# Expert down product and scatter on the whole of TensorE's array instead of on its halves

**Profiler page.** One profiled execution on the slowest core, in us unless ns is written; L12 is line 12 of the kernel. 1 busy time (PEld: TensorE's weight loads), 2 busy tenths in 40 slices (PEclk: granted clock), 3 DMA queues, 4 the chain that ended last, 5 costly groups with the idle time before them and its releaser, 6 DMA issues.

```text
span 810.9 us, 12423 instructions
## 1 busy us (share of the span) xinstructions
PE 769.2 (95%) x4448; PEld 587.8 (72%) x4448; DVE 529.9 (65%) x665; ACT 438.4 (54%) x599; POOL 131.9 (16%) x93
## 2 busy tenths in 40 slices
PE   6999999999999999899999999897999999999994
PEld 4887764989999999579899998574555555555552
DVE  3234434556566666653635466587899999999994
ACT  2143444444445445446354434636777777777773
POOL 0000001053223432400300000011112111121110
PEclk9999999999999999999999999788999999999998
DMA  9931222345455454414424545117999999999981
GB/s 354 422 135 53 104 103 104 105 156 208 163 200 181 181 198 166 155 53 157 156 105 156 181 183 198 62 57 289 335 396 413 399 398 412 395 403 407 396 357 54
DMA packets 25237, 181.47 MB, mean 224 GB/s; under 512 B 2800, under 2 KB 3056, under 8 KB 3568
## 3 DMA queue, kind: packets, MB, share of 16 engines
q1 hardware_dynamic: 25200, 180.97, 58.5%
HBM read 179.91 MB, written 1.05 MB: 223 GB/s over the span
## 4 chain that ended last, share of the span: by engine, by line
PE 80%; DVE 7%; ACT 5%; issue 5%; POOL 1%; DMA 1%; DVEq 0%; ACTq 0%; SPq 0%; POOLq 0%
PE psum L845 37%; PE psum L1064 9%; PE psum L1078 7%; PE psum L1087 4%; PE psum L514 4%; PE psum L541 4%; PE psum L639 3%; PE psum L549 2%; ACT weighted L1530 2%; DVE arena L2205 2%; PE psum L598 1%; ACT expert_w_high L444 1%; DVE ffn_w_low L449 1%; PE psum L1070 1%; DVE arena L1895 1%
## 5 line engine op out<-in xcount | busy, mean ns | idle before, releaser
L449 DVE TENSOR_TENSOR ffn_w_low<-ring,ffn_w_high 128x2048 fp32r<-128x2048 f32 x57 | 135.8, 2383 | 119.7 <-ACT ffn_w_high L444 119.6
L444 ACT ACTIVATE ffn_w_high<-ring 128x2048 fp32r<-128x2048 f32 x57 | 109.3, 1918 | 145.5 <-PE psum L845 145.3
L845 PE MATMUL psum<-ht_high,ffn_w_high 128*128 128x256 f32 x576 | 163.9, 285 | 2.3 <-DVE ht_low L1879 1.3
L845 PE MATMUL psum<-ht_high,ffn_w_low 128*128 128x256 f32 x576 | 163.1, 283 | 0.0
L845 PE MATMUL psum<-ht_low,ffn_w_high 128*128 128x256 f32 x576 | 163.1, 283 | 0.0
L449 DVE TENSOR_TENSOR expert_w_low<-ring,expert_w_high 128x2048 fp32r<-128x2048 f32 x48 | 109.9, 2289 | 16.3 <-ACT expert_w_high L444 15.5
L845 PEld LDWEIGHTS psum<-ht_high,ffn_w_high 128*128 128x128 f32 x576 | 110.5, 192 | 4.1 <-issue 2.1
L845 PEld LDWEIGHTS psum<-ht_low,ffn_w_high 128*128 128x128 f32 x576 | 110.6, 192 | 0.3
L845 PEld LDWEIGHTS psum<-ht_high,ffn_w_low 128*128 128x128 f32 x576 | 110.5, 192 | 0.0
L444 ACT ACTIVATE expert_w_high<-ring 128x2048 fp32r<-128x2048 f32 x48 | 91.5, 1906 | 8.7 <-DMA ring<-units_in 4.0
L1064 PE MATMUL psum<-expert_w_high,xw 128*128 128x512 f32 x192 | 84.0, 437 | 11.6 <-DVE arena L2205 10.6
(11 more groups left out here) (307 smaller groups left out, 1367.7 us busy)
## 6 DMA issues: line engine op xcount, KB each, us to landing
ring<-units_in SPq DMA_DIRECT2D x165, 1024.0 KB, 6.7
rows<-rows_in SPq DMA_DIRECT2D x1, 1688.0 KB, 12.6
arena<-bias_in SPq DMA_DIRECT2D x1, 1536.0 KB, 15.9
small<-small_in SPq DMA_DIRECT2D x1, 1232.0 KB, 25.3
const<-const_in SPq DMA_DIRECT2D x1, 1073.0 KB, 23.0
X<-x_in SPq DMA_DIRECT2D x2, 512.0 KB, 4.5
out<-HN SPq DMA_DIRECT2D x2, 512.0 KB, 3.4
vec<-vec_in SPq DMA_DIRECT2D x1, 113.5 KB, 5.1
```

Source lines behind the costliest of these rows:

```text
L444: nc.scalar.activation(parts_slot(n)[0], w, ACT.Copy).then_inc(hi_ready, 1)
L449: nc.vector.tensor_tensor(l, ring[:, n % RING, :], h.bitcast(fp32), SUB).then_inc(lo_ready, 1)
L845: last = mm(o, l[a], r[b], start=start and (a, b) == pairs[0], stop=stop and (a, b) == pairs[-1])
```

**Timings so far.**

| what | value |
|---|---|
| time, median of 3 runs | 812.95 us |
| profiled execution, its own time | 812.69 us |
| its span | 810.9 us |
| mean granted TensorE clock | 0.982 of full |
| busy: PE, PE weight load | 769.2 us (95%), 587.8 us (72%) |
| busy: DVE, ACT, POOL | 529.9 us (65%), 438.4 us (54%), 131.9 us (16%) |
| from 640 to 680 us: PE, DVE, ACT busy of 40 us | 39.05, 37.34, 31.54 us |
| from 640 to 680 us: granted clock, DMA share, rate | 1.00, 1.01, 400 GB/s |

**Task.**

```python
def expert_block(args):
    xb, e = args
    return (jax.nn.silu(xb @ w_gate[e]) * (xb @ w_up[e])) @ w_down[e]

y_rows = lax.map(expert_block, (x_blocks, block_e)).reshape(R, D)
y_rows = y_rows * row_w[:, None].astype(y_rows.dtype)
out = jnp.zeros((T + 1, D), y_rows.dtype).at[row_token].add(y_rows)[:T]
```

**Change tried.** AE is twice as wide, and the 64 columns of activations stand in it twice. So the down product has 128 result rows, of which rows 64 to 127 repeat rows 0 to 63, and its two column halves go to two PSUM banks. ScalarE writes the high part of all 128 rows by 1024 columns, and VectorE then overwrites rows 64 to 127 with the low part of the same 64 slots. The scatter contracts over 128 rows, high and low at once, in four matmuls instead of eight. The last expert, and the passes that serve an expert with more than 64 tokens, are changed in the same way.

```diff
-        AE, XWT = A.tile(2, CH), A.tile(KD, CH)
+        AE, XWT = A.tile(2, P), A.tile(KD, CH)
...
-            def expert_down(w, banks=(2, 2), at=0, size=512):
-                for f in range(2):
-                    for n in range(2):
-                        a = f * D + n * 512 + at
-                        last = mm(psum[n * CH:(n + 1) * CH, banks[n], 0:size], AE[:, f, :], w[:, a:a + size],
-                                  start=f == 0, stop=f == 1)
+            def expert_down(w):
+                for n in range(2):
+                    for f in range(2):
+                        a = f * D + n * 512
+                        last = mm(psum[:, 2 + n, :], AE[:, f, :], w[:, a:a + 512], start=f == 0, stop=f == 1)
                 return last
...
-            def scatter(par, tt, bank, first=False, final=False, columns=slice(0, 512)):
-
-                for part in range(2):
-                    for n in range(2):
-                        rows_of = slice(n * CH, (n + 1) * CH)
-                        last = mm(psum[:, bank + n, columns], W[rows_of, par, tt * P:(tt + 1) * P],
-                                  YH[rows_of, par, part * 512 + columns.start:part * 512 + columns.stop],
-                                  start=first and part == 0, stop=final and part == 1)
+            def scatter(par, tt, bank, first=False, final=False):
+
+                for n in range(2):
+                    last = mm(psum[:, bank + n, :], W[:, par, tt * P:(tt + 1) * P], YH[:, par, n * 512:(n + 1) * 512],
+                              start=first, stop=final)
                 return last
...
             for n in range(2):
-                expert_down(w, (n, n), n * 256, 256).then_inc(last_down, 1)
+                for f in range(2):
+                    a = f * D + n * 512
+                    last = mm(psum[:, n, :], AE[:, f, :], w[:, a:a + 512], start=f == 0, stop=f == 1)
+                last.then_inc(last_down, 1)
...
-                    last = scatter(last_e % 2, tt, 4 + 2 * tt, final=n == 1, columns=slice(n * 256, (n + 1) * 256))
+                    last = mm(psum[:, 4 + 2 * tt + n, :], W[:, last_e % 2, tt * P:(tt + 1) * P],
+                              YH[:, last_e % 2, n * 512:(n + 1) * 512], start=False, stop=True)
...
             def turned(e, i=0):
                 act.wait_ge(at_tr, i * 2 + (e + 1))
-                copy(AE, psum[:, 1, 0:2 * CH].rearrange("p (f n) -> p f n", f=2)).then_inc(ae_ready, 1)
+                copy(AE.rearrange("p f (d n) -> p f d n", d=2),
+                     psum[:, 1, 0:2 * CH].rearrange("p (f n) -> p f n", f=2).unsqueeze(2).to_broadcast([P, 2, 2, CH])
+                     ).then_inc(ae_ready, 1)
 
             def high_results(par, weight):
-                return nc.scalar.activation(YH[:, par, 0:512], psum[:, 2, :], ACT.Copy, scale=TW[:, ds(weight, 1)])
+                return nc.scalar.activation(YH[:, par, :], psum[:, 2:4, :].rearrange("p a b -> p (a b)"), ACT.Copy,
+                                            scale=TW[:, ds(weight, 1)])
...
-                nc.scalar.activation(YH[:, (EXPERTS - 1) % 2, n * 256:(n + 1) * 256], psum[:, n, 0:256], ACT.Copy,
+                nc.scalar.activation(YH[:, (EXPERTS - 1) % 2, n * 512:(n + 1) * 512], psum[:, n, :], ACT.Copy,
...
             def low_results(par, column):
-                return stt(YH[:, par, 512:], psum[:, 2, :], TW[:, ds(column + EXPERTS, 1)],
-                           YH[:, par, 0:512].bitcast(fp32), MUL, SUB)
+                y = YH[CH:P, par, :]
+                return stt(y, psum[CH:P, 2:4, :].rearrange("p a b -> p (a b)"), TW[CH:P, ds(column + EXPERTS, 1)],
+                           y.bitcast(fp32), MUL, SUB)
```

More of the change, by code:

```diff
@@ L2239, in _ @@
                 dve.wait_ge(last_hi, n + 1)
-                y = YH[:, (EXPERTS - 1) % 2, :]
-                stt(y[:, 512 + n * 256:512 + (n + 1) * 256], psum[:, n, 0:256], TW[:, 2 * EXPERTS - 1:2 * EXPERTS],
-                    y[:, n * 256:(n + 1) * 256].bitcast(fp32), MUL, SUB).then_inc(last_lo, 1)
+                y = YH[CH:P, (EXPERTS - 1) % 2, n * 512:(n + 1) * 512]
+                stt(y, psum[CH:P, n, :], TW[CH:P, 2 * EXPERTS - 1:2 * EXPERTS], y.bitcast(fp32), MUL, SUB
+                    ).then_inc(last_lo, 1)
             dve.wait_ge(total_ready, 1)
@@ L2265, in _ @@
                     dve.wait_ge(more_tr, t + 1)
-                    V_.tensor_copy(AE, psum[:, 1, 0:2 * CH].rearrange("p (f n) -> p f n", f=2)).then_inc(more_ae, 1)
+                    for d in range(2):
+                        last = V_.tensor_copy(AE[:, :, d * CH:(d + 1) * CH],
+                                              psum[:, 1, 0:2 * CH].rearrange("p (f n) -> p f n", f=2))
+                    last.then_inc(more_ae, 1)
                     dve.wait_ge(more_hi, t + 1)
```

**After the run.** The edit cost 2.8% of the run time.

| | before | after |
|---|---|---|
| time, median | 813.27 us | 834.69 us (834.45 to 837.15, 4 runs) |
| ratio, 95% interval | | 1.0276 (1.0261 to 1.0292) |
| profiled execution, its span | 812.69, 810.9 us | 834.61, 832.8 us |
| PE busy | 769.2 us (95%) | 798.2 us (96%) |
| one turn of an expert in the steady part | 7.81 us | 8.55 us |

The kernel became slower, as forecast, but by 21.4 us instead of 43 us. A turn is the time from one expert's transposes to the next one's. The median before is that of four executions, three from 812.69 to 813.58 us and one of 1239.98 us in a slower state.

The account below looks back on a forecast made before the run. TensorE was taken to set the experts' pace; 31 turns of about 1.35 us make 42, the last expert adds 1.8 and 0.5: 813 + 44 = 857, taken as 856 us, 8 times in 10 between 848 and 864.

Parts of the forecast that it names:

- down product: Each expert's eight down-product instructions on TensorE: from 1.89 to 3.65 us, at 0.456 us each, 1.76 us more.
- scatter: Each expert's scatter on TensorE: four whole matmuls take the same 1.12 us or 0.2 us less; 0.15 entered the sum.
- wait for the activation product: TensorE's wait at L2205 for VectorE's activation product, 8.0 us in all, about 0.27 us for each expert, should vanish.
- turn: One expert's pass, 7.81 us before: 31 turns grow by 1.76 - 0.15 - 0.27, about 1.35 us each, making 42 us.
- TensorE at its limit: In the experts TensorE sets the pace, so work added beyond 0.27 us for each expert lengthens the stage.
- the prediction's rival: Weight-split loop through ScalarE and VectorE ending at L2205 sets the pace; 808 us. No own chance; within 2% had 0.03.
- Changes of shape: Fewer array-shape changes save up to 0.2 us in the scatter; savings between kinds of matmul take 857 to 856 us.
- The last turn and what follows it: At the last expert: 1.8 us more of down product and 0.5 us of wider splits behind it.
- The wider splits: VectorE's low part grows from 0.735 to about 1.29 us, ScalarE's high part likewise; both are off the path afterwards.

**Why the direction was right and the size wrong.**

The kernel became slower by 21.4 us (813.27 to 834.69 us) because TensorE now multiplies the down weights on the whole array, once for each of the two column halves of the output, where it did both at once on the two halves of the array. That takes 3.43 instead of 1.87 to 1.89 us for each expert (3.69 instead of 1.95 us for the last), about 1.55 us more. Over half of this was given back in every turn, from three sources: the whole scatter, faster up matmuls behind the down product, and the wait for the activation product. The prediction had too little for the first and the last and nothing for the second, and it put the down product itself too high. In the steady part a turn went from 7.81 to 8.55 us (the forecast against the pieces of a turn of the kernel after and of a turn of the kernel before without its wait):

| term | forecast | found |
|---|---|---|
| down product | +1.76 | +1.56 |
| scatter | -0.15 | -0.20 |
| up matmuls behind the down product | 0 | -0.21 |
| wait for the activation product | -0.27 | -0.42 |
| turn | +1.34 | +0.73 |

**TensorE at its limit: right for after, wrong for before.** The prediction said that TensorE set the pace of the experts before the change. It was nearly, but not quite, so. With VectorE's split of one of an expert's weight units cut to half its columns, which takes nothing from TensorE, the kernel before fell to 797.59 us, and its steady turns to between 7.35 and 7.57 us, all TensorE in the chain. So a loop through the engines (up product, copy of the low rows, split on ScalarE, split on VectorE, activation product, up product) held the 7.81 us: the prediction's rival had the mechanism right for the kernel before. The same cut in the kernel after left the turn at 8.55 us: there TensorE alone sets it.

**The wait: mis-sized.** It was read as 8.0 us in all, 0.27 us for each expert, from TensorE's idle column. With the shortened split, a turn that waits for nothing took 7.39 us, so the wait had cost 7.81 - 7.39 = 0.42 us; the average steady turn of that run was 7.47 us, 0.35 us less than before, with small delays of another kind in every second turn. The idle column begins at the modelled end of the last matmul and leaves out the time in which a waiting TensorE no longer overlaps one matmul with the next. Measured from start to start, the timeline before shows the same: the last matmul ahead of the wait started at 664.55 us and the next at 665.16 us, 0.61 us where back-to-back matmuls start 0.23 us apart, so 0.38 us; one turn later (672.39 and 672.96 us) it is 0.57 - 0.23 = 0.34 us.

**The down product: mis-sized by 0.20 us.** A whole fp32 instruction was put at 0.456 us from another line's busy time divided by its count. In the kernel after it took 3.43/8 = 0.429 us. The other line's instructions stand in groups of four, and the chain of the kernel before has such a group at 0.43 us for each instruction:

```profile
92.44 1.72 PE psum L639 x4
```

Its busy time of 29.2 us for 64 instructions also counts the end of each group's last one, which nothing overlaps (one instruction lasts 0.59 us).

**Changes of shape: the missing term.** The forecast gave 0.15 us for the scatter, a size that no run had shown, and nothing for the groups behind it and behind the down product. Giving the down product back its pairs, with the same columns in the same time, made the kernel after slower by 11.1 us, to 845.79 us, 0.33 us in each turn but the first: 3.58 instead of 3.43 us for the product, and 2.53 instead of 2.33 us for the unchanged up matmuls behind it. Giving only the scatter back its pairs made it 846.80 us: 1.13 instead of 0.93 us for the scatter, and 3.63 instead of 3.43 us for the unchanged down product behind it. So full-array matmuls that follow a group of half-array pairs lose about 0.2 us here. The kernel before changed shape from the up product to 64 rows, to 64 columns and back in each turn, and all this is gone in the kernel after; only the transposes still differ. How much of the pairs' own 0.15 and 0.20 us falls at their start wasn't separated. The Trainium skill, "TensorEngine Tiling (Array Packing)", section "Key Properties", says that a change of the tiling mode drains TensorE. These runs agree, with 0.2 us for the unchanged group behind the change.

**Where the 22 us between forecast and result lie.** The 27 steady turns account for 27 x 1.35 - 19.7 = 16.8 us. The first three turns became shorter by 2.5 us instead of longer by 4: before they took 9.65, 8.84 and 8.90 us, after 7.81 (a turn without a scatter), 8.57 and 8.55 us. The chain tells each of the three turns before apart. In the first the loop was longer by 1.0 us, as six up matmuls took 2.56 instead of 1.60 us (mean clock 0.83 from 550 to 560 us), and by 0.9 us, as the activation product ran beside GpSimd for 1.33 instead of 0.41 us. The second was TensorE alone at a mean clock of 0.83 from 560 to 570 us: six up matmuls in 2.04 us and the scatter in 2.00 instead of 1.13 us. In the third, at full clock, the activation product took 1.51 us, which is the whole 1.1 us above 7.81. In the kernel after, TensorE's longer work hid the activation product, and the clock was full. The full clock is not shown to come from the change: with the down product or the scatter put back as pairs, the kernel after had a mean clock of 0.83 from 550 to 560 us and first turns of 9.55 and 9.24 us. The prediction priced these turns like all others. The last turn and what follows it grew by 3.4 us, much as forecast (1.35 us for the turn and 2.3 for the rest). Another 1.3 us of the profiled spans' difference lies ahead of the experts and isn't the change's.

**The rival.** That the loop sets the time alone and the kernel ends at 808 us was rightly held to be weak as to the time: the loop was there, but TensorE had 0.42 us of room in a turn, and the product took 1.56 us more.

**The wider splits: right.** VectorE's low part took 1.29 instead of 0.73 us and ScalarE's high part 1.12 instead of 0.69 us, and neither is in the chain after.

**What to carry to other kernels.**

Two products of 64 result rows that run side by side on the array should not be turned into whole ones by repeating rows: the same columns then pass twice. Before such a change is priced, count each change of the array's shape with the group that follows it, 0.15 to 0.2 us here for each group, and read a wait of TensorE from the start of one matmul to the start of the next and not from the idle column. A chain that mixes engines in each turn means that some of TensorE's new work may cost nothing (0.35 to 0.42 us of it here), and a chain of TensorE alone means that all of it counts. Which engine holds a loop is read from starts and ends in the timeline: the profile's chain named ScalarE's high part, which had been done for 0.8 us, and not VectorE's split.

**What the hardware showed that was not expected.**

**Less work, longer time.** With one of two pairs of the down product left out of the kernel before, the kernel took 855.4 us (846.73 to 870.33 us) instead of 812.76 us. In the profiled execution, of 870.33 us, TensorE stood idle for 1.94 us in a turn; matmuls after the wait started 0.43 us apart instead of 0.23, and the granted clock was 0.83 from 600 to 780 us. In the same turns the activation product that TensorE waits for ran beside GpSimd and took 1.40 instead of 0.41 us. The slower matmuls made about 1.5 us and the activation product 1.0 us of a turn that grew from 7.8 us to between 10.1 and 10.5 us. In the kernel after, whose turn is all TensorE, the clock was 1.00 from 550 us on.

**VectorE beside GpSimd.** The one-hot matrix of the scatter, the same 128 by 256 instruction in both kernels, took 1272 ns before and 339 ns after (groups by form from 600 to 780 us, the kernel before first):

```profile
L2184 DVE TENSOR_SCALAR token_onehot<-const,arena 128x256 fp32r<-128x256 f32 x23 | 29.2, 1272 | 0.0
```

```profile
L2187 DVE TENSOR_SCALAR token_onehot<-const,arena 128x256 fp32r<-128x256 f32 x21 | 7.1, 339 | 0.0
```

In the kernel before it ran while GpSimd's subtraction ran (from 664.93 us, GpSimd from 664.69 to 666.16 us), and so did the activation product in the third turn: 1.50 us instead of 0.41 us,

```profile
577.22 1.40 POOL L1658 TENSOR_TENSOR xw<-arena,xw 128x512 fp32r<-128x512 f32 x1 [6.08 <-ACT xw L1226]
577.40 1.50 DVE L2205 TENSOR_TENSOR arena<-arena 64x256 f32<-64x256 f32 x1
```

In the kernel after, GpSimd starts behind the one-hot instruction (663.78 against 662.41 us). VectorE's multiply and subtract from PSUM, which ran beside GpSimd there, kept its 1.29 us. The Trainium skill, "GPSIMD Engine Reference", section "8. Key points", says that GpSimd shares its SBUF interfaces with VectorE and contends with VectorE's instructions in a two-port mode or with two SBUF inputs. The traces agree for the activation product, which has two SBUF inputs and was held up, and for the multiply and subtract, which has one tensor from PSUM and one from SBUF and was not. The one-hot instruction has one SBUF tensor as input and was held up as well; whether it runs in a two-port mode no trace shows. In all, the one-hot instructions fell from 34.4 to 10.9 us while the low part grew from 22.8 to 40.0 us, so that VectorE's busy time, overlaps counted once, went from 529.9 to 526.1 us although its work grew.
